# An S5, attention and Fourier step on Trainium2: prologue products moved to GpSimd, a second scan state buffer, and one scratch buffer shared

## The chip, the cores and the metric

One Trainium2 chip with all 8 of its cores. Each core runs the same program on its own tokens, and no core talks to another: a core has 4 prompt sequences of 256 tokens (group "P") and one sample sequence of 1024 tokens (group "S"; cores i and i + 4 have the same one). The metric is the time of one execution in microseconds, that of the slowest core. In the rows PE is TensorE, PEld its weight loads, DVE is VectorE, ACT is ScalarE, POOL is GpSimd and SP is SyncE; a q behind the name (SPq) is the engine's queue of DMA issues.

## What is computed

Two layers. The first mixes the tokens with a bidirectional S5 state space model beside differential attention, the second with a grouped 2-D Fourier transform. Both are modulated by a condition vector and end in a residual and a normalisation. What the change touches is the state space model and the modulation:

```python
def _modulate_input(x, cond, w_mod_l, b_mod_l):
    m = jax.nn.silu(cond.astype(F32)) @ w_mod_l.astype(F32) + b_mod_l.astype(F32)
    shift, scale, gate = jnp.split(m[:, None, :], 3, axis=-1)
    ...

def _s5_bidir(u, lam_re, lam_im, log_dt, b_re, b_im, c_re, c_im, d_skip, h0_re, h0_im):
    ...
    for d in range(2):
        ...
        dt = jnp.exp(log_dt[d].astype(F32))[:, None]
        mag = jnp.exp(lr * dt)
        ar = mag * jnp.cos(li * dt)
        ai = mag * jnp.sin(li * dt)
        ...
        bbr = fr[..., None] * br - fi[..., None] * bi
        bbi = fr[..., None] * bi + fi[..., None] * br
        xr = jnp.einsum('blgn,gpn->blgp', uf, bbr)
        xi = jnp.einsum('blgn,gpn->blgp', uf, bbi)
        ...
        _, _, hr, hi = lax.associative_scan(_ssm_combine, (arb, aib, xr, xi), reverse=(d == 1), axis=1)
        y = y + jnp.einsum('blgp,gnp->blgn', hr, c_re[d].astype(F32)) \
              - jnp.einsum('blgp,gnp->blgn', hi, c_im[d].astype(F32))
```

There are 64 groups of 16 channels and 64 complex states, in two directions.

## The kernel before

The program is written engine by engine. A tracker (`Tracker.add`, L41) takes each instruction in program order with the buffers that it reads and writes, finds the instructions it depends on, and each engine later issues its own instructions in that order, with a wait ahead of an instruction for every semaphore that it needs (L86 to L101). An engine's queue is strictly in order.

**The prologue, `phase0`.** It has a block of its own, at whose end all engines meet. It turns the state space model into matrices for blocks of 8 tokens: tables EP and EN of powers of the complex factor (L268 to L282, VectorE multiplying and ScalarE writing the tables), the input vectors bbr and bbi (L298 to L303), and from them four operands of 128x(64x128): PRb, PIb, Qrb and nQib. Four rounds of 16 groups (L304) make each of them from two products, T1 and T2 (`prod`, L310, 128x2048), and one sum or difference (`comb`, L314; for nQib the instruction of L320). That is 12 instructions in a round and 48 in all, every one on VectorE, one after the other. TensorE then transposes PRb and PIb (L330, copied out by ScalarE at L332), and 16 rounds multiply P with Q on TensorE and mask the results on VectorE (L343 to L355) into Mop. Qrb and nQib are stored to memory (L322, L323), then the transposed operand (L334) and at the end Mop (L356).

**The main block, `Main`.** For each group it computes the modulation (`mod_vectors`, L457), the first layer (`s5_path`, `glu_path`, `attn_path`, `out_proj_postnorm`) and the second one. `mod_vectors` runs once for each layer: the second layer's one is issued between the matmuls and the normalisation of the first layer's output projection. It multiplies 12 pieces of weights (L472) and adds a bias (L474), which comes in six loads of 512 columns to the one buffer brep (L469, on SyncE's queue).

In `s5_path` the state is scanned over the 8-token blocks, for each half of the groups: 32 steps of 4 sequences in group P (tiles 128x256) and 128 steps of one sequence in group S (128x64). A step is four instructions on VectorE, q1 = ar*zz (L635), q2 = ai*zz swapped (L636), st = q1 + q2 (L637) and zz = st + input (L640). `store` (L628) copies each state as bf16 into Sb for the matmuls after the scan: the forward half of the partitions by ScalarE (L630), the backward half by GpSimd (L631). There is one buffer st, so L637 waits for the two copies of the step before. Beside these copies GpSimd issues the weight loads (`wload`, L454).

The scratch tiles tmp0 to tmp3 are shared; tmp2 and tmp3 hold the two attention maps of every other query block (L853, written at L893, read at L900).

Of the kernel before, what the change touches and what calls it, by code (L numbers as in the profile page):

```python
# [143 lines left out]
def phase0(nc, dr, sems):  # L144
    tr = Tracker(sems)
    es = contextlib.ExitStack()
    with es:
# [34 lines left out]
        bt2 = sb("bt2", [128, 64, 16], F32)  # L182
        T1 = sb("T1", [128, 16, 8, 16], F32)
        T2 = sb("T2", [128, 16, 8, 16], F32)
        PRb = sb("PRb", [128, 64, 128], BF16)
        PIb = sb("PIb", [128, 64, 128], BF16)
        Qrb = sb("Qrb", [128, 64, 128], BF16)
# [32 lines left out]
        k = 0  # L220
# [80 lines left out]
        A("dve", lambda e: e.tensor_tensor(out=bt1[:], in0=BI[:], in1=frb, op=ALU.mult), r=["BI", "fr"], w=["bt1"])  # L301
        A("dve", lambda e: e.tensor_tensor(out=bt2[:], in0=BR[:], in1=fib, op=ALU.mult), r=["BR", "fi"], w=["bt2"])
        A("dve", lambda e: e.tensor_tensor(out=bbi[:], in0=bt1[:], in1=bt2[:], op=ALU.add), r=["bt1", "bt2"], w=["bbi"])  # L303
        for gb in range(4):  # L304
            gs = slice(16 * gb, 16 * gb + 16)

            def prod(o, tab, vec, tn, vn, gs=gs):
                a0 = tab[:, gs, :].unsqueeze(3).to_broadcast([128, 16, 8, 16])
                a1 = vec[:, gs, :].unsqueeze(2).to_broadcast([128, 16, 8, 16])
                A("dve", lambda e, o=o, a0=a0, a1=a1: e.tensor_tensor(out=o[:], in0=a0, in1=a1, op=ALU.mult), r=[tn, vn], w=[o.name])  # L310

            def comb(dst, dn, op, gs=gs):
                ov = dst[:, gs, :].rearrange("q g (i m) -> q g i m", m=16)
                A("dve", lambda e, ov=ov, op=op: e.tensor_tensor(out=ov, in0=T1[:], in1=T2[:], op=op), r=[T1.name, T2.name], w=[dn])  # L314
            prod(T1, ENr, bbr, "EN", "bbr"); prod(T2, ENi, bbi, "EN", "bbi"); comb(PRb, "PRb", ALU.subtract)
            prod(T1, ENr, bbi, "EN", "bbi"); prod(T2, ENi, bbr, "EN", "bbr"); comb(PIb, "PIb", ALU.add)
            prod(T1, EPr, CR, "EP", "CR"); prod(T2, EPi, CI, "EP", "CI"); comb(Qrb, "Qrb", ALU.subtract)
            prod(T1, EPr, CI, "EP", "CI"); prod(T2, EPi, CR, "EP", "CR")
            ovq = nQib[:, gs, :].rearrange("q g (i m) -> q g i m", m=16)
            A("dve", lambda e, ovq=ovq: e.scalar_tensor_tensor(out=ovq, in0=T1[:], scalar=-1.0, in1=T2[:], op0=ALU.mult, op1=ALU.subtract),  # L320
              r=[T1.name, T2.name], w=["nQib"])
        A("sp", lambda e: e.dma_start(out=dr["s_opQ"][:, :, 0, :], in_=Qrb[:]), r=["Qrb"], w=["s_opQ0"], dk="s_opQ0")  # L322
        A("sp", lambda e: e.dma_start(out=dr["s_opQ"][:, :, 1, :], in_=nQib[:]), r=["nQib"], w=["s_opQ1"], dk="s_opQ1")  # L323
        k = 0
# [36 lines left out]
class Main:  # L361
# [18 lines left out]
    def alloc(self, es):  # L380
        nc = self.nc

        def sb(name, shape, dt):
            return es.enter_context(nc.sbuf_tensor("m_" + name, shape, dt))

        def ps(name, shape, dt):
            return es.enter_context(nc.psum_tensor("m_" + name, shape, dt))
        self.hT = sb("hT", [128, 8, 1024], BF16)
        self.AB = sb("AB", [128, 16384], BF16)
        self.C = sb("C", [128, 16384], BF16)  # L390
        self.T = sb("T", [128, 16384], BF16)
        self.wr = [sb(f"wr{i}", [128, 2048], BF16) for i in range(6)]
        self.mrep = sb("mrep", [128, 3072], F32)
        self.brep = sb("brep", [128, 512], F32)
        self.lngr = sb("lngr", [128, 1024], F32)
        self.lnbr = sb("lnbr", [128, 1024], F32)
        self.xt = [sb(f"xt{i}", [128, 1024], F32) for i in range(2)]
        self.xn = [sb(f"xn{i}", [128, 1024], F32) for i in range(2)]
        self.hb = [sb(f"hb{i}", [128, 1024], BF16) for i in range(2)]
        self.tmp = [sb(f"tmp{i}", [128, 512], F32) for i in range(4)]  # L400
        self.ost = [sb(f"ost{i}", [128, 1024], F32) for i in range(2)]
        self.stats = [sb(f"stats{i}", [128, 2, 6], F32) for i in range(2)]
        self.mv = [sb(f"mv{i}", [128, 2], F32) for i in range(2)]
# [24 lines left out]
        self.pf = [ps(f"pf{i}", [128, 512], F32) for i in range(6)]
        self.pt = [ps(f"pt{i}", [128, 8, 128], BF16) for i in range(2)]
# [27 lines left out]
    def mod_vectors(self, layer, cond_ap):  # L457
# [5 lines left out]
        for n in range(12):  # L463
            wv, wk = self.wload(dr["wmod"][layer][:, n * 256:(n + 1) * 256], 8, 256)
            pi = self.nxt("pf01", 2)
            p = self.pf[pi]
            if n % 2 == 0:
                nn = n // 2
                A("sp", lambda e, nn=nn: e.dma_start(out=self.brep[:], in_=dr["bmod"][layer][nn * 512:(nn + 1) * 512].partition_broadcast(128)),  # L469
                  w=["brep"], dk="brep")  # L470
            for kt in range(8):
                A("pe", lambda e, kt=kt, p=p, wv=wv: e.matmul(p[:, 0:256], lhsT=self.screp[:, kt, :], rhs=wv[:, kt, :], start=(kt == 0), stop=(kt == 7)),  # L472
                  r=["screp", wk], w=[f"pf{pi}"])
            A("dve", lambda e, n=n, p=p: e.tensor_tensor(out=self.mrep[:, n * 256:(n + 1) * 256], in0=p[:, 0:256],  # L474
                                                         in1=self.brep[:, (n % 2) * 256:(n % 2) * 256 + 256], op=ALU.add),
              r=[f"pf{pi}", "brep"], w=["mrep"])
# [60 lines left out]
    def s5_path(self, grp):  # L537
# [41 lines left out]
        for half in range(2):  # L579
# [37 lines left out]

            def csb(k):
                return cs(NS - 1 - k)
            st = self.st[:, :, :, 0:ns]  # L620
            zz = self.zz[:, :, :, 0:ns]
            zsw = self.zz[:, ::-1, :, 0:ns]
            q1 = self.q1[:, :, :, 0:ns]
# [1 line left out]
            ar = self.a8r[:, :, :, 0:ns]  # L625
            ai = self.a8i[:, :, :, 0:ns]

            def store(k):  # L628
                cf, cb_ = cs(k), csb(k)
                A("act", lambda e, cf=cf: e.activation(out=Sb[0:64, :, :, cf], in_=self.st[0:64, :, :, 0:ns], func=AF.Copy), r=["st"], w=["Sb0"])  # L630
                A("pool", lambda e, cb_=cb_: e.tensor_copy(out=Sb[64:128, :, :, cb_], in_=self.st[64:128, :, :, 0:ns]), r=["st"], w=["Sb1"])  # L631
            store(0)
            A("dve", lambda e, c0=cs(0): e.tensor_tensor(out=zz, in0=st, in1=Xp[:, :, :, c0], op=ALU.add), r=["st", "CX"], w=["zz"])
            for k in range(NS):
                A("dve", lambda e: e.tensor_tensor(out=q1, in0=ar, in1=zz, op=ALU.mult), r=["a8r", "zz"], w=["q1"])  # L635
                A("dve", lambda e: e.tensor_tensor(out=q2, in0=ai, in1=zsw, op=ALU.mult), r=["a8i", "zz"], w=["q2"])  # L636
                A("dve", lambda e: e.tensor_tensor(out=st, in0=q1, in1=q2, op=ALU.add), r=["q1", "q2"], w=["st"])  # L637
                if k < NS - 1:
                    store(k + 1)
                    A("dve", lambda e, cn=cs(k + 1): e.tensor_tensor(out=zz, in0=st, in1=Xp[:, :, :, cn], op=ALU.add), r=["st", "CX"], w=["zz"])  # L640
            if not isS:
                A("act", lambda e, g0=g0: e.activation(out=self.fin[:, :, :, g0:g0 + 32].rearrange("q r s g -> q r g s"),
                                                     in_=self.st[:, :, :, 0:4], func=AF.Copy), r=["st"], w=["fin"])
# [597 lines left out]
```

How the kernel before makes its waits and increments, by code:

```python
    def emit_engine(self, eng, e):  # L85
        waited = {}
        for (oe, emit, deps, token) in self.ops:
            if oe != eng:
                continue
            need = {}
            for (sid, val, sem, inc, deng) in deps:
                if deng == "pe" and eng == "pe":
                    continue
                if sid not in need or need[sid][0] < val:
                    need[sid] = (val, sem)
            for sid, (val, sem) in need.items():
                if waited.get(sid, 0) >= val:
                    continue
                e.wait_ge(sem, val)
                waited[sid] = val
            emit(e).then_inc(token[2], token[3])
# [9 lines left out]
    def final_waits(self, e, tokens):  # L111
        need = {}
        for (sid, val, sem, inc, deng) in tokens:
            if sid not in need or need[sid][0] < val:
                need[sid] = (val, sem)
        for sid, (val, sem) in need.items():
            e.wait_ge(sem, val)
```

## Time and profile before

| | |
|---|---|
| three runs | 4229.7, 4304.3 and 4312.4 us, median 4304.3 us |
| the profiled execution | 4225.8 us |
| its span on the slowest core | 4224.2 us (the eight cores: 4195.2 to 4224.2) |
| busy on that core | PE 1984.6 us (47%), DVE 1431.6 (34%), ACT 1342.4 (32%), POOL 512.3 (12%) |
| prologue | 0 to about 304 us |
| scans of group P | about 516 to 598 and 671 to 753 us |
| scans of group S | about 2224 to 2408 and 2488 to 2673 us |

A row of the page or of an answer names the engine, the line of the kernel, the operation and what it writes from what it reads. Times are in us and durations of one instruction in ns, except in the rows in order of time, where both are in us.

### The profile page before, as it was taken

How to read it: one execution, taken by the hardware profiler on the slowest of the kernel's cores; microseconds unless marked ns; L12 is line 12 of the kernel's file. 1: busy time of each engine (PE TensorE's matmuls, PEld its weight loads, DVE VectorE, ACT ScalarE, POOL GpSimd, SP SyncE). 2: the span in 40 equal slices, each digit the busy share in tenths (PEclk: the TensorE clock that was granted, in tenths of full speed). 3: DMA queues.
4: the chain of work that ended last, by engine and by line, in shares of the span. 5: the costliest groups of instructions: out<-in, count | busy, mean ns of one | idle time of the engine just before them, and what ended most of it. 6: DMA issues, size and time to landing. Idle time of an engine off the chain costs nothing.

```text
span 4224.2 us, 44606 instructions; the slowest of 8 cores (4195.2 to 4224.2 us)
## 1 busy us (share of the span) xinstructions
PE 1984.6 (47%) x13894; PEld 1129.5 (27%) x13894; DVE 1431.6 (34%) x2936; ACT 1342.4 (32%) x2081; POOL 512.3 (12%) x612
## 2 busy tenths in 40 slices
PE   0032410476667138993240010266767750288990
PEld 0021310234336013453130010123323350133470
DVE  2972365322222531113236636322222226010114
ACT  2011456554431123100143353455556402022101
POOL 0000044110001000110003313110000010100110
PEclk9965655687878569996565555589989875699995
DMA  2048100433335352583610010251212262511762
GB/s 25 0 112 123 39 28 23 60 43 45 53 44 70 83 85 20 56 86 80 119 41 8 16 36 1 45 51 15 26 15 31 26 93 85 72 18 11 77 62 75
DMA packets 468600, 210.80 MB, mean 50 GB/s; under 512 B 343184, under 2 KB 443280, under 8 KB 468112
## 3 DMA queue, kind: packets, MB, share of 16 engines
q0 software_dynamic: 343808, 110.38, 25.0%
q1 hardware_dynamic: 116336, 97.04, 8.3%
q8 instruction: 116, 1.90, 0.2%
q10 hardware_dynamic: 8224, 0.52, 0.1%
q14 instruction: 116, 0.95, 0.1%
HBM read 282.29 MB, written 35.98 MB: 75 GB/s over the span
## 4 chain that ended last, share of the span: by engine, by line
PE 39%; DVE 21%; ACT 10%; DMA 10%; issue 9%; DVEq 1%; POOL 1%; SPq 0%; ACTq 0%; POOLq 0%
PE m_pf L936 6%; PE m_pf L1028 5%; PE m_pf L764 4%; PE m_pf L1008 3%; DMA m_brep<-bmod 3%; PE m_pf L984 3%; PE m_pf L1033 3%; DVE m_zz L640 2%; DVE m_q L635 2%; DVE m_st L637 2%; PE m_pf L872 2%; DVE m_stats L485 2%; DVE m_q L636 2%; PE m_pf L905 2%; PE m_pf L558 1%
## 5 line engine op out<-in xcount | busy, mean ns | idle before, releaser
L631 POOL CAST m_T<-m_st 64x64 bf16<-64x64 f32 (+1 forms) x320 | 249.5, 780 | 726.9 <-DVE m_st L637 331.7
L630 ACT ACTIVATE m_T<-m_st 64x64 bf16<-64x64 f32 (+1 forms) x320 | 209.8, 656 | 332.5 <-DVE m_st L637 313.1
L662 PE MATMUL m_pf<-m_T 128*128 128x128 bf16 x256 | 41.9, 308 | 526.2 <-POOL m_T L631 345.2
L936 PE MATMUL m_pf<-m_wr,m_C 128*128 128x128 bf16 x4096 | 232.6, 220 | 10.6 <-DVE m_dummy L522 10.6
L936 PEld LDWEIGHTS m_pf<-m_wr,m_C 128*128 128x128 bf16 x4096 | 232.1, 99 | 14.6 <-issue 14.6
L1028 PE MATMUL m_pf<-m_AB,m_wr 128*128 128x512 bf16 x1024 | 231.4, 379 | 1.6 <-ACT m_AB L1012 1.6
L882 ACT ACTIVATE m_AB<-m_pf 128x512 bf16<-128x512 f32 (+1 forms) x448 | 210.8, 539 | 38.9 <-PE m_pf L872 33.6
L764 PE MATMUL m_pf<-m_hT,m_wr 128*128 128x512 bf16 x768 | 199.5, 418 | 27.8 <-DMA m_wr<-win_e 19.6
L506 PE MATMUL m_pt<-m_identb,m_hb 128*128 128x128 bf16 x256 | 32.4, 306 | 360.6 <-DVE m_hb L502 320.5
L994 DVE CAST m_T<-m_pf 128x512 bf16<-128x512 f32 x64 | 44.3, 692 | 437.1 <-PE m_pf L991 421.2
L472 PE MATMUL m_pf<-m_wr,m_screp 128*128 128x256 bf16 x384 | 73.8, 374 | 237.5 <-DVE m_screp L462 151.8
L662 PEld LDWEIGHTS m_pf<-m_T 128*128 128x128 bf16 x256 | 31.7, 145 | 526.8 <-issue 526.8
L454 POOL DMA_DIRECT2D m_wr<-win_e x88 | 77.6, 887 | 763.8 <-PE m_pf L764 546.1
L984 PE MATMUL m_pf<-m_hT,m_wr 128*128 128x512 bf16 x512 | 117.0, 388 | 105.3 <-DMA m_wr<-win_o 104.0
L872 PE MATMUL m_pf<-m_AB 128*128 128x512 bf16 (+1 forms) x448 | 135.4, 373 | 54.9 <-DVE m_ost L819 45.1
L1008 PE MATMUL m_pf<-m_C,m_T 128*128 128x512 bf16 (+1 forms) x768 | 147.4, 343 | 19.9 <-ACT m_T L996 16.3
L487 ACT ACT_TABLE_LOAD x6 | 7.7, 1283 | 449.0 <-DVE m_mv L486 449.0
L1037 DVE SCALAR_TENSOR_TENSOR m_C<-m_pf,m_bfno,m_tmp 128x512 bf16<-128x512 f32 x64 | 48.1, 751 | 288.0 <-PE m_pf L1028 197.5
L1028 PEld LDWEIGHTS m_pf<-m_AB,m_wr 128*128 128x128 bf16 x1024 | 100.1, 98 | 122.7 <-issue 2.3
L905 PE MATMUL m_pf<-m_tmp,m_onesf 128*128 128x512 f32 x64 | 65.2, 1123 | 140.1 <-DVE m_tmp L902 140.1
L1036 ACT ACTIVATE m_tmp<-m_pf 128x512 f32<-128x512 f32 x64 | 38.2, 597 | 281.6 <-PE m_pf L1033 276.8
L635 DVE TENSOR_TENSOR m_q<-m_a8r,m_zz 128x64 f32<-128x64 f32 (+1 forms) x320 | 115.9, 362 | 34.5 <-DVE m_zz L640 1.7
(260 smaller groups left out, 4153.8 us busy)
## 6 DMA issues: line engine op xcount, KB each, us to landing
m_wr<-wmod POOLq DMA_DIRECT2D x48, 512.0 KB, 10.9
m_wr<-win_e POOLq DMA_DIRECT2D x80, 256.0 KB, 5.7
m_wr<-wfno POOLq DMA_DIRECT2D x32, 512.0 KB, 6.6
m_xt<-xp SPq DMA_DIRECT2D x16, 512.0 KB, 3.9
m_T<-s_opW SPq DMA_DIRECT2D x32, 256.0 KB, 2.6
m_T<-s_opQ SPq DMA_DIRECT2D x32, 256.0 KB, 2.6
m_wr<-wout_e POOLq DMA_DIRECT2D x16, 512.0 KB, 7.8
x1s<-m_ost SPq DMA_DIRECT2D x16, 512.0 KB, 2.9
```

Source lines behind the costliest of these rows:

```text
L630: A("act", lambda e, cf=cf: e.activation(out=Sb[0:64, :, :, cf], in_=self.st[0:64, :, :, 0:ns], func=AF.Copy), r=["st"], w=["Sb0"])
L631: A("pool", lambda e, cb_=cb_: e.tensor_copy(out=Sb[64:128, :, :, cb_], in_=self.st[64:128, :, :, 0:ns]), r=["st"], w=["Sb1"])
L635: A("dve", lambda e: e.tensor_tensor(out=q1, in0=ar, in1=zz, op=ALU.mult), r=["a8r", "zz"], w=["q1"])
L764: A("pe", lambda e, p=p, kt=kt, wv=wv, ts=ts: e.matmul(p[:], lhsT=wv[:, kt, :], rhs=self.hT[:, kt, ts], start=(kt == 0), stop=(kt == 7)), ...
L872: A("pe", lambda e, p2=p2, kbase=kbase, m=m, qoff=qoff, nqs=nqs: e.matmul(p2[:, 0:nqs], lhsT=kT[:, kbase:kbase + 128], rhs=qTm[m][:, q0 + ...
L882: A("act", lambda e, p2=p2, pti=pti, nqs=nqs: e.activation(out=PT[pti][:, 0:nqs], in_=p2[:, 0:nqs], func=AF.Exp, scale=0.125), r=[f"pf{pj} ...
L905: A("pe", lambda e, p2=p2: e.matmul(p2[:, 0:nq], lhsT=self.onesf[:], rhs=t0[:, 0:nq], start=True, stop=True), r=["onesf", "tmp0"], w=[f"pf ...
L936: A("pe", lambda e, p=p, t4=t4, tt=tt, kt=kt, wv=wv: e.matmul(p[:, t4 * 128:(t4 + 1) * 128], lhsT=yT[:, kt, tt * 128:(tt + 1) * 128], rhs= ...
L984: A("pe", lambda e, p=p, kt=kt, kt2=kt2, ts=ts, wv=wv: e.matmul(p[:], lhsT=wv[:, kt, kt2 * 128:(kt2 + 1) * 128], rhs=self.hT[:, kt, ts], s ...
L1008: A("pe", lambda e, p=p, tt=tt, tl=tl, f2=f2, co=co, tab=tab, ks=ks, nk1=nk1, n=n: e.matmul(p[:, 0:nk1], lhsT=ucs[:, tt, co + f2 * 128:co ...
L1028: A("pe", lambda e, p=p, kt=kt, wf=wf, ts=ts: e.matmul(p[:], lhsT=wf[:, kt, :], rhs=mixedT[:, kt, ts], start=(kt == 0), stop=(kt == 15)), ...
L1033: A("pe", lambda e, p2=p2, kt=kt, wz=wz, ts=ts: e.matmul(p2[:], lhsT=wz[:, kt, :], rhs=self.hT[:, kt, ts], start=(kt == 0), stop=(kt == 7) ...
```

## The change

Three edits.

- In the prologue, the 24 products and sums that make Qrb and nQib run on GpSimd, with scratch tiles T3 and T4 of their own; those for PRb and PIb stay on VectorE with T1 and T2. nQib is now a sum of products with negated vectors nCR and nCI, which two new VectorE multiplies make ahead of the rounds.
- In the scan the state alternates between st and a second buffer st2; the last step always writes st.
- The buffer brep is dropped; the bias pieces are loaded to tmp3.

```diff
+        A("dve", lambda e: e.tensor_scalar_mul(out=nCR[:], in0=CR[:], scalar1=-1.0), r=["CR"], w=["nCR"])
+        A("dve", lambda e: e.tensor_scalar_mul(out=nCI[:], in0=CI[:], scalar1=-1.0), r=["CI"], w=["nCI"])
         for gb in range(4):
             gs = slice(16 * gb, 16 * gb + 16)
...
-            prod(T1, EPr, CR, "EP", "CR"); prod(T2, EPi, CI, "EP", "CI"); comb(Qrb, "Qrb", ALU.subtract)
-            prod(T1, EPr, CI, "EP", "CI"); prod(T2, EPi, CR, "EP", "CR")
-            ovq = nQib[:, gs, :].rearrange("q g (i m) -> q g i m", m=16)
-            A("dve", lambda e, ovq=ovq: e.scalar_tensor_tensor(out=ovq, in0=T1[:], scalar=-1.0, in1=T2[:], op0=ALU.mult, op1=ALU.subtract),
-              r=[T1.name, T2.name], w=["nQib"])
+            prod(T3, EPr, CR, "EP", "CR", eng="pool"); prod(T4, EPi, CI, "EP", "CI", eng="pool"); comb(Qrb, "Qrb", ALU.subtract, ta=T3, tb=T4, eng="pool")
+            prod(T3, EPr, nCI, "EP", "nCI", eng="pool"); prod(T4, EPi, nCR, "EP", "nCR", eng="pool"); comb(nQib, "nQib", ALU.add, ta=T3, tb=T4, eng="pool")
...
-        self.brep = sb("brep", [128, 512], F32)
...
+        self.st2 = sb("st2", [128, 2, 32, 4], F32)
...
-                A("sp", lambda e, nn=nn: e.dma_start(out=self.brep[:], in_=dr["bmod"][layer][nn * 512:(nn + 1) * 512].partition_broadcast(128)),
-                  w=["brep"], dk="brep")
+                A("sp", lambda e, nn=nn: e.dma_start(out=self.tmp[3][:], in_=dr["bmod"][layer][nn * 512:(nn + 1) * 512].partition_broadcast(128)),
+                  w=["tmp3"], dk="brep")
...
-            def store(k):
+            def store(k, sbuf, skey):
                 cf, cb_ = cs(k), csb(k)
...
+            cur, curk = self.st, "st"
             for k in range(NS):
+                nxt_, nxtk = (self.st2, "st2") if cur is self.st else (self.st, "st")
+                if k == NS - 1:
+                    nxt_, nxtk = self.st, "st"
...
-                A("dve", lambda e: e.tensor_tensor(out=st, in0=q1, in1=q2, op=ALU.add), r=["q1", "q2"], w=["st"])
+                A("dve", lambda e, nxt_=nxt_: e.tensor_tensor(out=nxt_[:, :, :, 0:ns], in0=q1, in1=q2, op=ALU.add), r=["q1", "q2"], w=[nxtk])
+                cur, curk = nxt_, nxtk
                 if k < NS - 1:
-                    store(k + 1)
+                    store(k + 1, cur, curk)
```

## Rows read from the trace of the kernel before

**Rows 1.** The page, the chain that ended last, share of the span by engine
```profile
PE 39%; DVE 21%; ACT 10%; DMA 10%; issue 9%; DVEq 1%; POOL 1%; SPq 0%; ACTq 0%; POOLq 0%
```
**Rows 2.** The chain in order of time from 60 us: start, length, what; first piece
```profile
304.80 0.06 issue
```
**Rows 3.** Busy time of each engine in stretches of the prologue
```profile
core 3: us, PE busy (x) PEld busy (x) DVE busy (x) ACT busy (x) POOL busy (x), PEclk, DMA share, GB/s
...
96.60:119.10 22.50, 0.00 (x0) 0.00 (x0) 16.25 (x57) 10.08 (x32) 0.00 (x0) 1.00 0.01 2
119.10:231.10 112.00, 16.12 (x129) 12.59 (x130) 108.63 (x49) 16.37 (x16) 0.00 (x0) 1.00 0.05 11
231.10:297.50 66.40, 21.27 (x255) 13.98 (x255) 54.16 (x112) 0.00 (x0) 0.00 (x0) 0.51 0.38 108
```
**Rows 4.** Instructions by line: one of eight forms of L310, and L320 (ns min/median/max)
```profile
L310 DVE TENSOR_TENSOR p_T<-p_EPr,p_CR x4: 2292/2292/2292, 133.1 to 217.1; 128x2048 f32<-128x2048 f32 x4
...
L320 DVE SCALAR_TENSOR_TENSOR p_nQib<-p_T x4: 2292/2292/2293, 144.7 to 228.7; 128x2048 bf16<-128x2048 f32 x4
```
**Rows 5.** End of the products and of the prologue: instructions in time, and line L332
```profile
228.66 2.29 DVE L320 SCALAR_TENSOR_TENSOR p_nQib<-p_T 128x2048 bf16<-128x2048 f32 x1
...
297.47 0.33 SPq L356 DMA_DIRECT2D s_opM<-p_Mop  x1
...
L332 ACT ACTIVATE p_Wop<-p_pW x16: 1023/1023/1024, 211.2 to 229.2; 128x1024 bf16<-128x1024 bf16 x16
```
**Rows 6.** Instructions by line: GpSimd's store copy, both groups
```profile
L631 POOL CAST m_T<-m_st x320: 466/579/1793, 487.0 to 2672.1; 64x64 bf16<-64x64 f32 x128, 64x256 bf16<-64x256 f32 x32
```
**Rows 7.** GpSimd and VectorE in time, start of group P's first scan
```profile
487.05 1.31 POOL L631 CAST m_T<-m_st 64x256 bf16<-64x256 f32 x1 [114.95 <-DVE m_st L614]
518.43 1.79 POOL L631 CAST m_T<-m_st 64x256 bf16<-64x256 f32 x1 [30.07 <-DVE m_st L637]
...
516.87 0.43 DVE L635 TENSOR_TENSOR m_q<-m_a8r,m_zz 128x256 f32<-128x256 f32 x1
...
517.87 0.43 DVE L637 TENSOR_TENSOR m_st<-m_q 128x256 f32<-128x256 f32 x1 [0.24 <-DVE m_q L636]
518.40 0.64 DVE L640 TENSOR_TENSOR m_zz<-m_st,m_C 128x256 f32<-128x256 f32 x1
519.15 0.73 DVE L635 TENSOR_TENSOR m_q<-m_a8r,m_zz 128x256 f32<-128x256 f32 x1
519.80 0.41 DVE L636 TENSOR_TENSOR m_q<-m_a8i,m_zz 128x256 f32<-128x256 f32 x1
```
**Rows 8.** GpSimd and VectorE in time, one step of group S's scan
```profile
2240.12 0.47 POOL L631 CAST m_T<-m_st 64x64 bf16<-64x64 f32 x1 [0.87 <-DVE m_st L637]
...
2240.17 0.37 DVE L640 TENSOR_TENSOR m_zz<-m_st,m_C 128x64 f32<-128x64 f32 x1 [0.18 <-DVE m_st L637]
```
**Rows 9.** Groups by line and shape: busy, mean ns, idle before and its releasers
```profile
L640 DVE TENSOR_TENSOR m_zz<-m_st,m_C 128x64 f32<-128x64 f32 x254 | 69.9, 275 | 27.3 <-DVE m_st L637 1.3
L637 DVE TENSOR_TENSOR m_st<-m_q 128x64 f32<-128x64 f32 x256 | 69.8, 273 | 57.2 <-DVE m_q L636 55.0 <-POOL m_T L631 0.5
...
L637 DVE TENSOR_TENSOR m_st<-m_q 128x256 f32<-128x256 f32 x64 | 27.2, 425 | 14.9 <-POOL m_T L631 13.4 <-DVE m_q L636 1.6
```
**Rows 10.** What L637's engine sat idle for: us, times
```profile
  POOL m_T L631: 13.9, 59
```
**Rows 11.** Second layer's bias in group P: SyncE, VectorE and TensorE in time
```profile
1271.57 122.05 SPq L469 DMA_DIRECT2D m_brep<-bmod  x6
...
1284.33 0.74 DVE L900 SCALAR_TENSOR_TENSOR m_tmp<-m_tmp,m_nlam 128x512 f32<-128x512 f32 x1
...
1358.69 3.72 PE L472 MATMUL m_pf<-m_wr,m_screp 128*128 128x256 bf16 x32 [1.72 <-DVE m_screp L462]
```
**Rows 12.** Instructions by line: a VectorE multiply and add with constants
```profile
L668 DVE TENSOR_SCALAR m_tmp<-m_tmp x32: 426/427/490, 599.0 to 2720.1; 128x512 f32<-128x512 f32 x32
```
**Rows 13.** ScalarE in time: the last write of the table EP
```profile
96.28 0.31 ACT L276 ACTIVATE p_EPi<-p_ci 64x64 f32<-64x64 f32 x1
```

More of the change, by code:

```diff
@@ L169, in phase0 @@
         CI = sb("CI", [128, 64, 16], F32)
+        nCR = sb("nCR", [128, 64, 16], F32)
+        nCI = sb("nCI", [128, 64, 16], F32)
         cin = [sb(f"cin{i}", [128, 2, 64], F32) for i in range(2)]
@@ L184, in phase0 @@
         T2 = sb("T2", [128, 16, 8, 16], F32)
+        T3 = sb("T3", [128, 16, 8, 16], F32)
+        T4 = sb("T4", [128, 16, 8, 16], F32)
         PRb = sb("PRb", [128, 64, 128], BF16)
@@ L303, in phase0, with prod @@
         A("dve", lambda e: e.tensor_tensor(out=bbi[:], in0=bt1[:], in1=bt2[:], op=ALU.add), r=["bt1", "bt2"], w=["bbi"])
+        A("dve", lambda e: e.tensor_scalar_mul(out=nCR[:], in0=CR[:], scalar1=-1.0), r=["CR"], w=["nCR"])
+        A("dve", lambda e: e.tensor_scalar_mul(out=nCI[:], in0=CI[:], scalar1=-1.0), r=["CI"], w=["nCI"])
         for gb in range(4):
             gs = slice(16 * gb, 16 * gb + 16)
-            def prod(o, tab, vec, tn, vn, gs=gs):
+            def prod(o, tab, vec, tn, vn, gs=gs, eng="dve"):
@@ L308, in prod, with comb @@
                 a0 = tab[:, gs, :].unsqueeze(3).to_broadcast([128, 16, 8, 16])
                 a1 = vec[:, gs, :].unsqueeze(2).to_broadcast([128, 16, 8, 16])
-                A("dve", lambda e, o=o, a0=a0, a1=a1: e.tensor_tensor(out=o[:], in0=a0, in1=a1, op=ALU.mult), r=[tn, vn], w=[o.name])
-            def comb(dst, dn, op, gs=gs):
+                A(eng, lambda e, o=o, a0=a0, a1=a1: e.tensor_tensor(out=o[:], in0=a0, in1=a1, op=ALU.mult), r=[tn, vn], w=[o.name])
+            def comb(dst, dn, op, gs=gs, ta=T1, tb=T2, eng="dve"):
@@ L313, in comb @@
                 ov = dst[:, gs, :].rearrange("q g (i m) -> q g i m", m=16)
-                A("dve", lambda e, ov=ov, op=op: e.tensor_tensor(out=ov, in0=T1[:], in1=T2[:], op=op), r=[T1.name, T2.name], w=[dn])
+                A(eng, lambda e, ov=ov, op=op, ta=ta, tb=tb: e.tensor_tensor(out=ov, in0=ta[:], in1=tb[:], op=op), r=[ta.name, tb.name], w=[dn])
             prod(T1, ENr, bbr, "EN", "bbr"); prod(T2, ENi, bbi, "EN", "bbi"); comb(PRb, "PRb", ALU.subtract)
             prod(T1, ENr, bbi, "EN", "bbi"); prod(T2, ENi, bbr, "EN", "bbr"); comb(PIb, "PIb", ALU.add)
-            prod(T1, EPr, CR, "EP", "CR"); prod(T2, EPi, CI, "EP", "CI"); comb(Qrb, "Qrb", ALU.subtract)
@@ L474, in mod_vectors @@
             A("dve", lambda e, n=n, p=p: e.tensor_tensor(out=self.mrep[:, n * 256:(n + 1) * 256], in0=p[:, 0:256],
-                                                         in1=self.brep[:, (n % 2) * 256:(n % 2) * 256 + 256], op=ALU.add),
-              r=[f"pf{pi}", "brep"], w=["mrep"])
+                                                         in1=self.tmp[3][:, (n % 2) * 256:(n % 2) * 256 + 256], op=ALU.add),
+              r=[f"pf{pi}", "tmp3"], w=["mrep"])
         A("dve", lambda e: e.tensor_scalar_add(out=self.mrep[:, 1024:2048], in0=self.mrep[:, 1024:2048], scalar1=1.0), r=["mrep"], w=["mrep"])
@@ L619, in csb @@
                 return cs(NS - 1 - k)
-            st = self.st[:, :, :, 0:ns]
+            stb = [self.st, self.st2]
             zz = self.zz[:, :, :, 0:ns]
@@ L626, in s5_path @@
             ai = self.a8i[:, :, :, 0:ns]
-            def store(k):
+            def store(k, sbuf, skey):
                 cf, cb_ = cs(k), csb(k)
[L630 to L633, printed above, removed]
@@ L634, in s5_path @@
-            for k in range(NS):
+                A("act", lambda e, cf=cf, sbuf=sbuf: e.activation(out=Sb[0:64, :, :, cf], in_=sbuf[0:64, :, :, 0:ns], func=AF.Copy), r=[skey], w=["Sb0"])
+                A("pool", lambda e, cb_=cb_, sbuf=sbuf: e.tensor_copy(out=Sb[64:128, :, :, cb_], in_=sbuf[64:128, :, :, 0:ns]), r=[skey], w=["Sb1"])
+            store(0, self.st, "st")
+            A("dve", lambda e, c0=cs(0): e.tensor_tensor(out=zz, in0=self.st[:, :, :, 0:ns], in1=Xp[:, :, :, c0], op=ALU.add), r=["st", "CX"], w=["zz"])
@@ L635, in s5_path @@
+            cur, curk = self.st, "st"
+            for k in range(NS):
+                nxt_, nxtk = (self.st2, "st2") if cur is self.st else (self.st, "st")
+                if k == NS - 1:
+                    nxt_, nxtk = self.st, "st"
+                    if cur is self.st:
+                        pass
                 A("dve", lambda e: e.tensor_tensor(out=q1, in0=ar, in1=zz, op=ALU.mult), r=["a8r", "zz"], w=["q1"])
                 A("dve", lambda e: e.tensor_tensor(out=q2, in0=ai, in1=zsw, op=ALU.mult), r=["a8i", "zz"], w=["q2"])
-                A("dve", lambda e: e.tensor_tensor(out=st, in0=q1, in1=q2, op=ALU.add), r=["q1", "q2"], w=["st"])
+                A("dve", lambda e, nxt_=nxt_: e.tensor_tensor(out=nxt_[:, :, :, 0:ns], in0=q1, in1=q2, op=ALU.add), r=["q1", "q2"], w=[nxtk])
+                cur, curk = nxt_, nxtk
@@ L638, in s5_path @@
                 if k < NS - 1:
-                    store(k + 1)
-                    A("dve", lambda e, cn=cs(k + 1): e.tensor_tensor(out=zz, in0=st, in1=Xp[:, :, :, cn], op=ALU.add), r=["st", "CX"], w=["zz"])
+                    store(k + 1, cur, curk)
+                    A("dve", lambda e, cn=cs(k + 1), cur=cur: e.tensor_tensor(out=zz, in0=cur[:, :, :, 0:ns], in1=Xp[:, :, :, cn], op=ALU.add), r=[curk, "CX"], w=["zz"])
             if not isS:
```

## The prediction

> **What bounds the kernel now.** I read the page's chain of work first. No engine bounds the whole span: the chain that ended last is split between TensorE, VectorE, ScalarE and DMA [rows 1]. So each edit has to be priced in its own stage. The chain has another limit: it begins at 304.80 us [rows 2], after the prologue (phase0), because all engines meet between the prologue's block and the main one. What the prologue takes is therefore added to the time one for one, whoever is last in it.
>
> The busy time by stretches comes next [rows 3]. From 96.6 to 119.1 us VectorE works in short bursts behind ScalarE. From 119.1 to 231.1 it is busy for 108.63 of 112.0 us, while GpSimd does nothing at all: the 48 products and sums of the four group blocks. Then comes a loop in which VectorE and TensorE alternate, and GpSimd is again idle. In that 112 us stretch VectorE alone sets the pace: 112.0/48 = 2.33 us for one instruction, 2.29 us in its row [rows 4]. The last of the 48 writes nQib at 228.66; the store of the last prologue result leaves at 297.47, 66 us later [rows 5], and none of that moves if nQib moves.
>
> For the scan I read the forms by line, the waits of the state write (L637) and the instructions in time [rows 6 to 10]. For the bias I read the SyncE queue beside the matmuls that need it [rows 11].
>
> **Part 1: 24 of the 48 prologue instructions go to GpSimd.** VectorE loses 24 x 2.33 = 56.0 us. It gains two multiplies by -1 over 128x1024; the nearest row is 128x512 at 0.43 us [rows 12], so each lies between 0.43 and 0.85; I take 0.7 and 1.4 for both. They stand in VectorE's path, ahead of all products. The scale by -1 of the old nQib step costs nothing extra today, so nothing more is saved there.
>
> GpSimd's first product needs EP, complete when ScalarE's last EP write ends (96.28 + 0.31 = 96.6) [rows 13], and CR, which is older. The first three (two products, one sum) can start at 96.6; the fourth needs nCI, after VectorE's old 119.1 plus 1.4. Behind it GpSimd's own queue is in order, and nothing else of GpSimd's is needed until the main block.
>
> If the two engines ran side by side freely, the price of one GpSimd instruction, X, would decide: 21 of them after 120.5 end later than today's 231 as soon as X is above (231 - 120.5)/21 = 5.3 us. But the scan shows that they don't. The GpSimd cast of 64x256 takes 1.31 us at 487.05, with VectorE idle, and 1.79 at 518.43, under VectorE's two-input additions; VectorE's q1 product of 128x256 takes 0.43 us at 516.87 with GpSimd idle and 0.73 at 519.15 with the cast running [rows 7]. In the other group's scan a cast that starts just ahead of VectorE's addition takes 0.47 and the addition 0.37, where the line's mean is 0.275 [rows 8, 9]. So a GpSimd read of SBUF and a VectorE instruction with two SBUF inputs hold each other up, and who is first decides which is late. All 24 products and sums that move, and all 24 that stay, have two inputs in SBUF.
>
> The Trainium skill ("SBUF — State Buffer", section "SBUF: two separate sides") states this as an exclusive lock: whichever of the two starts first has the shared port pair for its whole instruction. The trace agrees on the exclusion, not on the whole instruction: VectorE's q2 at 519.80 takes 0.41 us inside the cast, no longer than q1 undisturbed. By the rule's letter the sum is the one below with X as the whole instruction.
>
> Price of X. No row has a two-input GpSimd instruction. Below: VectorE's own 2.29 us for the shape. Above: the cast's slope, (1.31 - 0.47)/192 elements = 4.4 ns, times 2048 plus 0.2 = 9.2 us, with 0.47 the shortest 64x64 cast [rows 6, 7]; that cast scatters 2-byte results, so it is a ceiling. What matters under exclusion is how long GpSimd keeps VectorE out: q1 was stretched by 0.30 us for a read of 256 elements, 1.17 ns each, so two inputs of 2048 are 4096 x 1.17 = 4.8 us. I take 4.8, an estimate, because it comes from the row in which the hold itself is seen, and keep 2.29 and 9.2 as ends.
>
> The Trainium skill's "GPSIMD Engine Reference", section "Performance versus the Vector engine", gives 4497 ns for a 2048-element fp32 two-input addition; no run here shows it. With 4.5 in place of 4.8 the sum would be 7 us lower.
>
> With exclusion the two engines' work is added, whatever the order: 24 x 4.8 = 115.2 in, 56.0 out, 1.4 in. What GpSimd does while VectorE waits for ScalarE in the 22.5 us before the products is free: VectorE is busy for 16.25 of them [rows 3], so 6.2 at most. Sum: 115.2 - 56.0 + 1.4 - 6.2 = +54.4 us. Transposes of PRb and PIb start with the kept products; ScalarE's last copy of them now starts at 229.2 [rows 5], about when nQib ends. If they slip with the kept products, they stay under nQib's new end.
>
> **Part 2: two scan state buffers.** The state write waits for the two store copies of the step before. The rows give GpSimd 59 such releases, 13.9 us in all [rows 10]; all idle time ahead of L637 is 57.2 + 14.9 = 72.1 us [rows 9]. But the write also needs q2, and at 517.87, with no cast since 488.4, it still stood idle for 0.24 us after q2 [rows 7]; the mean is 72.1/320 = 0.225. The store copies are nearly done when q2 is, and each step still has its waits on two steps ago to issue. So the cover is gone but the next thing late is q2, at the same time. Gain between 0 and, if the gap fell to that of the one-wait zz addition (27.3/254 = 0.107), 72.1 - 320 x 0.107 = 37.9 us. I take 4, near the low end, as 517.87 is the row without the wait. The stretching of q1 by the cast stays: the cast still starts with the addition.
>
> **Part 3: the bias goes into tmp3.** One buffer takes the place of one, and the waits per piece stay. Only the first load of a layer-1 set moves: it was issued at 1271.57; now it waits for tmp3's last attention reader, at 1284.33 + 0.74. Behind it on SyncE stand only the next bias pieces. The first matmul that leads to its use starts at 1358.69 [rows 11], so 73 us of output projection hide it; without that cover it would cost 13.5 us. Cost 0.
>
> **Sum.** The profiled execution took 4225.8 us (span 4224.2 and 1.6 around it), near the lowest of the three runs shown (4229.7, 4304.3, 4312.4) and 78 below their median; the sum is made on its own time: 4225.8 + 54.4 - 4 = 4276 us, +1.2%.
>
> **Rivals.**
> - *Free overlap.* GpSimd and VectorE run side by side because the long streams interleave instead of shutting each other out. Then GpSimd ends at 120.5 + 21 x 4.8 = 221.3, 9.7 before today's 231: 4225.8 - 9.7 - 4 = 4212; with X = 2.29 VectorE's 24 (120.5 + 56 = 176.5) and some 10 us for PIb's eight transpose copies (16 take 211.2 to 230.2 today [rows 5]) bind, 44 earlier: 4225.8 - 44 - 4 = 4178. It decides when VectorE's products stay at 2.29 us and X is under 5.3. For it: q2 ran inside a cast. Against: q1 did not.
> - *Slow GpSimd.* Exclusion and an X near the cast's slope: 9.2 x 24 = 220.8, so 4225.8 + 220.8 - 56.0 + 1.4 - 6.2 - 4 = 4382. Over 2% slower from X = 6.2 on. For it: the only GpSimd rows. Against: they scatter their writes; the products write whole rows.
> - *The scan wait is worth all its idle time.* 37.9 instead of 4, with exclusion: 4242. Against: the 0.24 us at 517.87.
> - *The double buffer does nothing* is within 4 us of the forecast and is counted with it.
>
> **How the numbers follow.** Exclusion with X from 3.8 to 6.2: 0.60, 4252 to 4310. Free overlap: 0.16. Slow GpSimd: 0.18. Scan gain: 0.06. The predicted time is that of the first, 4276. The range goes down to the upper half of free overlap, 4208, and up to X = 8.1, 4356; outside lie about 0.08 on each side. Two per cent, what a measurement of this kernel can tell from no change, is 85 us: faster needs under 4141, below the lowest case worked out here, 0.01; slower is the slow GpSimd case, 0.18; the rest, 0.81, is within.
>
> **What would show it.** Right: 24 GpSimd rows of 128x2048, VectorE's products stretched or spaced to about 7 us, the last prologue store near 352 instead of 297.5, L637's idle still near 0.2 us, the bias wait unchanged. Wrong: products still at 2.29 us while GpSimd runs, X far from 4.8, or L637's idle down to 0.1.

## The result and the profile after

The changed kernel is slower: the ratio to the kernel before is 1.0089, with a 95% interval from 1.0066 to 1.0111, about 38 us on 4226. The medians of all ten runs, 4300.5 us after and 4308.3 before, say otherwise only because on either kernel some runs are disturbed and some 70 to 160 us longer; ratios here come from the undisturbed ones. The profiled execution took 4265.3 us against 4225.8, its span 4263.8 against 4224.2.

All of the difference lies ahead of the main block: the store of the last prologue result leaves at 340.08 us, where it left at 297.47 [rows 5], 42.6 later, and 3.2 of that lie ahead of the last write of the table EP (96.6 and 99.8), which moves by some us from run to run. The first line is the page's head, the next two the busy times of the engines and the chain's shares, as in [rows 1].

```profile
span 4263.8 us, 44611 instructions; the slowest of 8 cores (4227.6 to 4263.8 us)
...
PE 1985.8 (47%) x13894; PEld 1133.5 (27%) x13894; DVE 1463.5 (34%) x2914; ACT 1342.8 (31%) x2081; POOL 646.8 (15%) x636
...
PE 38%; DVE 21%; ACT 11%; DMA 10%; issue 10%; DVEq 1%; SPq 0%; ACTq 0%; POOL 0%; POOLq 0%
```

GpSimd has 24 instructions and 134.5 us more. VectorE has 24 big ones fewer, and is still busy 31.9 us longer: its rows got longer. The busy times in the stretches that answer to those of [rows 3] (columns as there) say where:

```profile
99.75:131.46 31.71, 0.00 (x0) 0.00 (x0) 26.73 (x58) 10.09 (x32) 11.77 (x3) 1.00 0.01 1
131.46:264.39 132.93, 7.94 (x64) 6.28 (x64) 131.37 (x27) 8.19 (x8) 122.89 (x21) 1.00 0.11 25
264.39:340.10 75.71, 28.74 (x320) 19.87 (x320) 54.16 (x113) 8.20 (x8) 0.00 (x0) 0.51 0.20 68
```

The run-up to the products takes 31.7 us where it took 22.5, the products, with the two new multiplies by -1 ahead of them, 132.9 where they took 112.0, and the stretch after them 75.7 where it took 66.4. In the middle one both engines are shown busy nearly all the time, VectorE with 27 instructions where it had 49. Instructions in order of time (start, length, both in us), first GpSimd's, then VectorE's, then the start of the masking:

```profile
99.96 3.66 POOL L316 TENSOR_TENSOR p_T<-p_EPr,p_CR 128x2048 f32<-128x2048 f32 x1 [99.27 <-ACT p_EPi L280]
...
150.77 5.53 POOL L316 TENSOR_TENSOR p_T<-p_EPr,p_CR 128x2048 f32<-128x2048 f32 x1
156.26 5.71 POOL L316 TENSOR_TENSOR p_T<-p_EPi,p_CI 128x2048 f32<-128x2048 f32 x1
162.11 6.36 POOL L320 TENSOR_TENSOR p_Qrb<-p_T 128x2048 bf16<-128x2048 f32 x1
168.61 5.52 POOL L316 TENSOR_TENSOR p_T<-p_EPr,p_nCI 128x2048 f32<-128x2048 f32 x1
...
100.67 3.03 DVE L249 TENSOR_TENSOR p_nr<-p_t 128x64 f32<-128x64 f32 x1 [1.08 <-ACT p_ENr L280]
...
152.70 5.74 DVE L316 TENSOR_TENSOR p_T<-p_ENi,p_bbr 128x2048 f32<-128x2048 f32 x1
158.55 5.56 DVE L320 TENSOR_TENSOR p_PIb<-p_T 128x2048 bf16<-128x2048 f32 x1
164.22 6.40 DVE L316 TENSOR_TENSOR p_T<-p_ENr,p_bbr 128x2048 f32<-128x2048 f32 x1
...
251.27 6.37 POOL L320 TENSOR_TENSOR p_nQib<-p_T 128x2048 bf16<-128x2048 f32 x1
...
262.10 2.29 DVE L320 TENSOR_TENSOR p_PIb<-p_T 128x2048 bf16<-128x2048 f32 x1
265.30 9.21 ACT L335 ACTIVATE p_Wop<-p_pW 128x1024 bf16<-128x1024 bf16 x8 [1.38 <-PE p_pW L333]
274.39 0.69 DVE L352 TENSOR_TENSOR p_T<-p_pMf,p_maskF 128x512 f32<-128x512 f32 x1 [10.00 <-PE p_pMb L349]
```

Two rows of the kernel before, to set beside these: the addition that is the one at 100.67, and the first masking instruction.

```profile
97.50 0.22 DVE L245 TENSOR_TENSOR p_nr<-p_t 128x64 f32<-128x64 f32 x1 [1.08 <-ACT p_ENr L276]
...
231.98 0.69 DVE L349 TENSOR_TENSOR p_T<-p_pMf,p_maskF 128x512 f32<-128x512 f32 x1 [1.02 <-PE p_pMb L346]
```

A GpSimd product takes 3.66 us with little beside it and 5.52 to 5.71 with VectorE's products; VectorE's products and sums take 5.56 to 6.41 where they took 2.29 [rows 4]. Each row contains the wait for the other engine, and the two finish by turns. A short VectorE addition of 0.22 us, caught behind a GpSimd product, lasts 3.03 us (100.67). Three pairs pass from 150.77 to 168.61, in 17.84 us; three VectorE instructions need 7.0 of it, which leaves 10.84, or 3.61 us for each of GpSimd's: its hold, the time by which it keeps VectorE from working. As soon as GpSimd is done, VectorE's last sum takes 2.29 us again. The eight copies of the PIb transposes then run with nothing beside them, and masking begins at 274.39, 10.0 us after that sum has ended; before it was 1.0 us (228.66 + 2.29 to 231.98).

The table counts from the end of the last write of the table EP to the first masking instruction.

| kernel | last EP write ends | masking begins | between |
|---|---|---|---|
| before | 96.6 | 232.0 | 135.4 |
| after | 99.8 | 274.4 | 174.6 |
| parts 2 and 3 alone | 97.2 | 233.0 | 135.8 |
| part 1 alone | 95.0 | 270.5 | 175.5 |
| VectorE's products first | 97.6 | 275.0 | 177.4 |
| bbr and bbi in PSUM | 98.8 | 233.7 | 134.9 |
| the same, balanced | 96.9 | 226.4 | 129.5 |

After minus before is 39.2 us, the difference of the spans (39.6) but for 0.4.

In the scan nothing moved. These are the groups by line and shape (busy, mean ns, idle before) of the state write, which answer to [rows 9]:

```profile
L646 DVE TENSOR_TENSOR m_st<-m_q 128x64 f32<-128x64 f32 x256 | 69.8, 273 | 57.8 <-DVE m_q L645 56.0 <-POOL m_T L634 0.2
...
L646 DVE TENSOR_TENSOR m_st<-m_q 128x256 f32<-128x256 f32 x64 | 27.2, 425 | 14.3 <-POOL m_T L634 11.1 <-DVE m_q L645 2.7
```

57.8 + 14.3 = 72.1 us of idle time, as before to the tenth. The rows still name GpSimd's copy for 11.1 us, though the write no longer needs the latest one: what is left is the wait on the copy before that. In 47 of the 64 steps the trace has three waits ahead of the write, VectorE's own first, each 0.07 us behind the one before, so those on the copies were met when their turn came, and the name is only that of the wait that the profile puts last.

### The profile page after: what moved, and what is told of

Same layout as the page of the kernel before. It is cut to its first block, busy times and chain, and to the rows that moved or that the text cites. A ratio compares the mean times of both kernels' runs of the same rounds, so it can differ in the third digit from the quotient of the medians.

```text
span 4263.8 us, 44611 instructions; the slowest of 8 cores (4227.6 to 4263.8 us)
## 1 busy us (share of the span) xinstructions
PE 1985.8 (47%) x13894; PEld 1133.5 (27%) x13894; DVE 1463.5 (34%) x2914; ACT 1342.8 (31%) x2081; POOL 646.8 (15%) x636
## 4 chain that ended last, share of the span: by engine, by line
PE 38%; DVE 21%; ACT 11%; DMA 10%; issue 10%; DVEq 1%; SPq 0%; ACTq 0%; POOL 0%; POOLq 0%
PE m_pf L946 6%; PE m_pf L1038 5%; PE m_pf L774 3%; PE m_pf L1018 3%; DMA m_tmp<-bmod 3%; PE m_pf L994 3%; PE m_pf L1043 3%; DVE m_zz L650 2%; DVE m_st L646 2%; DVE m_q L644 2%; PE m_pf L882 2%; DVE m_q L645 2%; DVE m_stats L488 2%; PE m_pf L915 2%; PE m_pf L561 1%
## 5 line engine op out<-in xcount | busy, mean ns | idle before, releaser
L946 PE MATMUL m_pf<-m_wr,m_C 128*128 128x128 bf16 x4096 | 235.1, 222 | 10.8 <-DVE m_dummy L525 10.8
```

The lines of the kernel that those rows point to most:

```text
L946: A("pe", lambda e, p=p, t4=t4, tt=tt, kt=kt, wv=wv: e.matmul(p[:, t4 * 128:(t4 + 1) * 128], lhsT=yT[:, kt, tt * 128:(tt + 1) * 128], rhs= ...
```

## The experiments

**e1: parts 2 and 3 alone.** The prologue is that of before (edit against the changed kernel).

```diff
-            prod(T3, EPr, CR, "EP", "CR", eng="pool"); prod(T4, EPi, CI, "EP", "CI", eng="pool"); comb(Qrb, "Qrb", ALU.subtract, ta=T3, tb=T4, eng="pool")
+            prod(T1, EPr, CR, "EP", "CR"); prod(T2, EPi, CI, "EP", "CI"); comb(Qrb, "Qrb", ALU.subtract)
...
```

> Parts 2 and 3 alone (second scan state buffer, bias in tmp3), the prologue as before. Theory: the write of the state was held by the result of q2 and not by the store copies, so its idle time stays near 72 us in 320 steps and the time is that of before, within 4 us. Rival 1: the scan wait was worth something, 4 to 38 us faster. Rival 2: the waits for bias pieces, 143.2 us before and 153.0 after in all, are longer because of tmp3, so this is some 10 us slower than before.

Measured: ratio 0.9975 (0.9944 to 1.0006), no change that can be told. The idle time ahead of the state write is 58.3 + 14.5 = 72.8 us. The waits for bias pieces, in total, times and longest (us), after first and then in this run:

```profile
DVE m_mrep L477 <- DMA m_tmp<-bmod: 153.0, 20, 11.6
```
```profile
DVE m_mrep L474 <- DMA m_tmp<-bmod: 142.5, 19, 11.4
```

With tmp3 they are 142.5 us here, against 143.2 with brep before: the 153.0 of the changed kernel's profile is that execution's own. Theory held; both rivals fall, the first so far as the interval allows (it ends 24 us below and 3 above).

**e2: part 1 alone.** The main block is that of before (edit against the changed kernel).

```diff
+        self.brep = sb("brep", [128, 512], F32)
...
-        self.st2 = sb("st2", [128, 2, 32, 4], F32)
...
```

> Part 1 alone (24 products and sums on GpSimd). Theory: the whole difference of the changed kernel comes from here, about 37 us slower than before (ratio 1.009), with VectorE's kept products at 5.6 to 6.4 us instead of 2.29 and the first masking of Mop near 274 us instead of 232. Rival: part of the difference is in the main block, and this one is clearly less than 37 us slower.

Measured: ratio 1.0095 (1.0059 to 1.0130), the changed kernel's 1.0089 over again; VectorE's kept products and sums take 5.56 us and more while GpSimd works, masking begins at 270.5 and 175.5 us after EP. Theory held, the rival falls: the slowdown is the prologue's.

**e3: VectorE's products first, then GpSimd's.** The two loops are separated, and GpSimd's first product waits for PIb.

```diff
             prod(T1, ENr, bbi, "EN", "bbi"); prod(T2, ENi, bbr, "EN", "bbr"); comb(PIb, "PIb", ALU.add)
-            prod(T3, EPr, CR, "EP", "CR", eng="pool"); ...
+        for gb in range(4):
+            gs = slice(16 * gb, 16 * gb + 16)
...
+            prod(T3, EPr, CR, "EP", "CR", eng="pool", xr=["PIb"]); ...
```

> The changed kernel, with all VectorE products for PRb and PIb in a first loop and GpSimd's first product made to wait for PIb: the two engines no longer work at the same time. Theory (exclusion): the overlap bought nothing, so the products of both engines take their undisturbed times (VectorE 2.29 us; GpSimd 3.5 us for a product and 3.9 for a sum, 87 us for 24) and nQib ends near 266 us. The PIb transposes, which in the changed kernel stand behind the last sum for 10 us, are hidden, so masking begins near 267 instead of 274: some 8 us faster than the changed kernel, about 28 us slower than before. Rival (GpSimd is slow by itself, 5.5 to 6.4 us an instruction, and VectorE is merely slowed by it): 24 of them take 143 us, masking begins near 320, some 45 us slower than the changed kernel.

Measured: ratio 1.0100 (1.0060 to 1.0140), not to be told from the changed kernel's 1.0089. VectorE's last sum, then GpSimd alone, instructions in time:

```profile
174.90 2.29 DVE L320 TENSOR_TENSOR p_PIb<-p_T 128x2048 bf16<-128x2048 f32 x1
...
177.41 3.66 POOL L329 TENSOR_TENSOR p_T<-p_EPr,p_CR 128x2048 f32<-128x2048 f32 x1 [176.71 <-ACT p_Wop L346]
181.03 3.66 POOL L329 TENSOR_TENSOR p_T<-p_EPi,p_CI 128x2048 f32<-128x2048 f32 x1
184.83 4.51 POOL L333 TENSOR_TENSOR p_Qrb<-p_T 128x2048 bf16<-128x2048 f32 x1
189.48 3.66 POOL L329 TENSOR_TENSOR p_T<-p_EPr,p_nCI 128x2048 f32<-128x2048 f32 x1
```

VectorE's products and sums all take 2.28 or 2.29 us. GpSimd starts when the last of them has ended, at 177.19, although the bracket names ScalarE. All sixteen products take 3.66 us and all eight sums 4.49 to 4.51; none takes 5.5. So GpSimd is not slow by itself, and the rival falls. But the theory's number missed too: it said 8 us faster than the changed kernel, and the time between EP and masking is 2.8 us longer. Its price was near the hold of the contended rows (3.61 us), although the first three rows of the changed kernel's GpSimd, 3.66, 3.65 and 4.50 us, stood beside short instructions only; alone, one instruction costs (189.48 - 177.41)/3 = 4.02 us, because the part of a GpSimd instruction in which it does not keep VectorE out (0.4 us of 4.0) is then no longer covered by VectorE. 24 x 0.41 = 9.8 us is what the overlap of the changed kernel buys, out of 56; the tail of 10 us that was taken away is paid back with it.

**e4: bbr and bbi in PSUM.** VectorE's 16 products then have one input in SBUF and one in PSUM; its 8 sums have two in SBUF as before. With that pT becomes a part of pMf, and bbr and bbi are each written in two halves.

```diff
-        bbr = sb("bbr", [128, 64, 16], F32)
-        bbi = sb("bbi", [128, 64, 16], F32)
...
+        pT = pMf[:, 0, :]
+        bbr = ps("bbr", [128, 64, 16], F32)
+        bbi = ps("bbi", [128, 64, 16], F32)
```

> The changed kernel with bbr and bbi kept in PSUM: VectorE's 16 products for PRb and PIb then have one input in SBUF and one in PSUM, its 8 sums still have two in SBUF. Theory (what excludes is two SBUF inputs on VectorE against a GpSimd read of SBUF): the products stay at 2.3 us and only the 8 sums are held up by GpSimd, GpSimd's 21 instructions after the start take 21 x 3.6 plus 8 x 2.3 = 94 us, masking begins near 230 us instead of 274: some 40 us faster than the changed kernel and within 5 us of before. Rival (any two long streams slow each other, wherever the operands are): products stay at 5.6 us and more, and the time is that of the changed kernel.

Measured: ratio 0.9972 (0.9926 to 1.0019), the time of before. VectorE and GpSimd in time:

```profile
152.43 2.29 DVE L320 TENSOR_TENSOR p_T<-p_ENr,p_bbr 128x2048 f32<-128x2048 f32 x1
154.63 2.28 DVE L320 TENSOR_TENSOR p_T<-p_ENi,p_bbi 128x2048 f32<-128x2048 f32 x1
155.99 4.50 POOL L324 TENSOR_TENSOR p_Qrb<-p_T 128x2048 bf16<-128x2048 f32 x1
157.02 5.61 DVE L324 TENSOR_TENSOR p_PRb<-p_T 128x2048 bf16<-128x2048 f32 x1
160.63 5.52 POOL L320 TENSOR_TENSOR p_T<-p_EPr,p_nCI 128x2048 f32<-128x2048 f32 x1
```

Every product of VectorE takes 2.28 or 2.29 us with GpSimd running beside it, and every one of its sums is stretched (4.59 to 5.66). The same engines, the same tables EN and EP, the same lengths: only the second SBUF input is gone. That settles VectorE's side of what excludes. GpSimd's instructions read and write SBUF in every run, so which of the two keeps VectorE out no run shows. It does not make the offload pay: masking begins 134.9 us after EP against 135.4 (134.9 to 135.0 on all eight cores), because GpSimd's 24 instructions are now the longest path (the last ends at 232.4, VectorE's at 212.2).

**e5: before, with VectorE's own wait issued last.** Where an instruction of VectorE waits for several semaphores, the one that its own engine sets comes last; nothing else is changed.

```diff
+            own = {id(x) for x in self.eng_sems[eng]}
+            order = list(need.items())
+            if eng == "dve":
+                order.sort(key=lambda t: t[0] in own)
-            for sid, (val, sem) in need.items():
+            for sid, (val, sem) in order:
```

> The kernel before, with one thing changed: where a VectorE instruction has several waits, the one on VectorE's own earlier instruction is issued last. Theory (the 0.22 us ahead of the state write is q2's completion followed by waits on ScalarE and GpSimd that are already met, each some 0.07 us to issue): in group S the waits on the store copies are issued while q2 runs, the idle time per step falls from 0.22 to about 0.11 us and 256 steps give 29 us; in group P the GpSimd copy ends with q2, so the gap stays near 0.2; some 25 to 30 us faster than before. Rival (the gap is how long q2's result takes to be seen): nothing changes.

**e6: parts 2 and 3 with the same order of waits.** The prologue is that of before (edit against the kernel before).

```diff
+                order.sort(key=lambda t: t[0] in own)
...
+        self.st2 = sb("st2", [128, 2, 32, 4], F32)
```

> Parts 2 and 3 alone, the prologue as before, and VectorE's own wait issued last as in the run beside it. Theory: with two state buffers the waits on the copies are met in group P too, so the idle time ahead of the state write falls to about 0.11 us in all 320 steps, some 35 us in all against before: 8 us more than with one buffer. Rival: as before, nothing changes.

Measured: e5 0.9921 (0.9888 to 0.9955), e6 0.9889 (0.9832 to 0.9945; four runs). The state write, first with one buffer (e5), then with two (e6):

```profile
L641 DVE TENSOR_TENSOR m_st<-m_q 128x64 f32<-128x64 f32 x256 | 69.8, 273 | 28.5 <-DVE m_q L640 2.6 <-POOL m_T L635 0.3
...
L641 DVE TENSOR_TENSOR m_st<-m_q 128x256 f32<-128x256 f32 x64 | 27.2, 425 | 13.6 <-POOL m_T L635 11.4 <-DVE m_q L640 1.9
```
```profile
L647 DVE TENSOR_TENSOR m_st<-m_q 128x64 f32<-128x64 f32 x256 | 69.8, 273 | 27.7 <-DVE m_q L646 2.0
...
L647 DVE TENSOR_TENSOR m_st<-m_q 128x256 f32<-128x256 f32 x64 | 27.2, 425 | 7.0 <-DVE m_q L646 0.5
```

In group S the idle time is halved with either number of buffers (57.2 to 28.5 and 27.7, 0.11 us a step). Both theories held, and the rival, that nothing changes, falls. In group P it stays at 13.6 with one buffer and falls to 7.0 with two. The trace keeps the waits themselves too, as instructions that the views leave out, and they show why. One wait takes 0.07 us. In group S of the kernel before, the state write starts 0.10 us (median) behind the end of q2 where no wait stands behind VectorE's own one (16 of 256 steps), 0.17 us where one does (66) and 0.24 us where two do (174). The order there is that of a Python set (`deps`, L46) and differs from step to step; e5 and e6 make it the first of these in every step.

So the double buffer does what it says, it is worth 7.4 us in the trace (42.1 against 34.7 us of idle time), and it is worth that only once the waits that it makes early are also issued early. In its own form it takes the lateness out of two waits and leaves their issue behind q2. The difference between the two ratios, 0.0032 or some 13 us, lies inside the intervals; the trace, not the times, shows the 7.

**e7: bbr and bbi in PSUM, balanced, with the order of waits.** It is e4 with the order of e5; the last three instructions of nQib go back to VectorE.

```diff
-            prod(T3, EPr, nCI, ...
+            if gb < 3:
+                prod(T3, EPr, nCI, "EP", "nCI", eng="pool"); prod(T4, EPi, nCR, "EP", "nCR", eng="pool"); comb(nQib, "nQib", ALU.add, ta=T3, tb=T4, eng="pool")
+            else:
+                prod(T1, EPr, nCI, "EP", "nCI"); prod(T2, EPi, nCR, "EP", "nCR"); comb(nQib, "nQib", ALU.add)
```

> The changed kernel with bbr and bbi in PSUM, the last three instructions of nQib given back to VectorE, and VectorE's own wait issued last. Theory: VectorE is done with PIb near 212 us and GpSimd with its 21 near 220, so masking begins near 223 us against 232 before, 9 us faster in the prologue, and with the order of waits 40 us or more faster than before. Rival: the prologue gains 9 us and the waits nothing, some 10 us faster.

Measured: ratio 0.9881 (0.9852 to 0.9911), 50 us faster than before and 88 faster than the changed kernel. Masking begins at 226.4, not 223, 129.5 us after EP (on all eight cores): the three instructions given back have two SBUF inputs again, and while GpSimd's last three run the products take 5.57 and 6.59 us. Of the 50 us the prologue has 5.9 and the scan 37.7 (its idle time is 27.7 + 6.7); the 6 that are left lie within the interval. Theory held but for 3 us of the prologue, and the rival falls. The two products, then the state write:

```profile
210.62 5.57 DVE L324 TENSOR_TENSOR p_T<-p_EPr,p_nCI 128x2048 f32<-128x2048 f32 x1
216.11 6.59 DVE L324 TENSOR_TENSOR p_T<-p_EPi,p_nCR 128x2048 f32<-128x2048 f32 x1
```
```profile
L657 DVE TENSOR_TENSOR m_st<-m_q 128x64 f32<-128x64 f32 x256 | 69.8, 273 | 27.7 <-DVE m_q L656 2.0
...
L657 DVE TENSOR_TENSOR m_st<-m_q 128x256 f32<-128x256 f32 x64 | 27.2, 425 | 6.7
```

Whether it beats e6 can't be told from the times; the intervals overlap.

## Why the prediction was right or wrong

The mechanism, that the work of the two engines adds up and the kernel gets slower, held. The step that failed is the price of one GpSimd instruction, X: 4.8 us taken, a hold of 3.61 measured. Two smaller terms failed the other way, the part of GpSimd's work that was taken as free and the transposes that were put at nothing, and the base on which the sum was set made a slowdown look like a gain.

*The size and the direction.* The forecast of 4276 was made on the profiled execution's own time, 4225.8: 50 us, 1.2% slower. The same execution of the changed kernel took 4265.3, 39.5 longer, and the ratio says 0.9%. The mechanism gave the direction. But 4276 set beside the median of 4304 reads as a gain: the base was the failing there. The sum was made on the profiled execution's time, 78 us below the median of the three times shown, so the difference should have been forecast as a ratio to that execution, 1.012.

*Part 1, the exclusion: right.* VectorE's products at 5.74 to 6.42 us beside GpSimd (e2), GpSimd's at 3.66 alone (e3) and VectorE's at 2.29 with one input moved to PSUM (e4) show it. The rival of free overlap is out, and so is the slow GpSimd. The Trainium skill ("SBUF — State Buffer", section "SBUF: two separate sides") names the pair that excludes, two SBUF inputs on VectorE against a GpSimd read of SBUF; e4 agrees on VectorE's side to the instruction.

*The price X: wrong, 4.8 for 3.61 us.* This is the mis-sized term: 24 x 1.19 = 28.6 us too much, and 3.61 lies below even the 3.8 to 6.2 of the main case. The 0.30 us by which a cast stretched q1 [rows 7] was read as the time of 256 element reads and scaled up sixteen times, to 4096 reads. Measured it is 3.61/4096 = 0.88 ns a read, not 1.17. What else the 0.30 us of a cast with another access pattern held no run shows. The Trainium skill's "GPSIMD Engine Reference", section "Performance versus the Vector engine", has 4497 ns for a two-input addition of this length: e3's sums take 4.49 to 4.51 us, its products 3.66.

*The overlap with the run-up: wrong by 4.6 us.* Three GpSimd instructions at the hold need 10.8 us there; the run-up grew by 9.2 (31.7 against 22.5), so 1.6 us were free and not 6.2. The prediction had all of VectorE's idle time, its "at most", as the free time. But most of VectorE's waits for ScalarE there are 0.5 to 0.6 us long, and three short additions that came behind a GpSimd instruction lasted 3.03, 3.70 and 4.53 us instead of 0.22.

*The transposes: wrong by 9.0 us.* "If they slip with the kept products, they stay under nQib's new end" failed. With 21 GpSimd instructions left against 24 of VectorE, taken by turns, VectorE ends last: PIb at 264.4, 6.8 us behind nQib. The cover of PIb's copies was the Q work behind it on VectorE, which is what moved. So masking begins 10.0 us after the last sum instead of 1.0, and the stretch up to the last store, which the prediction had as fixed, grows from 66.4 to 75.7 us. This term was costed at nothing, with its cover named and not checked against the turn-taking.

*The sum by its own terms.* 24 x 3.61 - 56.0 + 1.2 - 1.6 = 30.2 (the 1.2 are the two new multiplies, forecast at 1.4), with 9.0 for the tail 39.2; measured 39.2. The forecast's 54.4 was closer than its terms deserved, by luck: -28.6 of price against +4.6 and +9.0. The last prologue store left at 340.1 us, not near 352.

*Part 2: the gain right (4 forecast, 0 measured), its reason half right.* The prediction said that q2 would be late next at the same time, and it named the waits still to be issued without a price. It is not q2's result that takes 0.22 us. About half of that is the met waits behind it: with the order changed, the gap falls to 0.11. The rival that gave the scan all its idle time, 37.9 us, is what e6 reached (72.1 - 34.7 = 37.4), by another edit. And 517.87, the row without a late copy [rows 7], was the right row for the change and the wrong one for the cause: it too has three waits to issue, VectorE's own first.

*Part 3: right*, at nothing (e1).

## What to carry to other kernels

Before an elementwise instruction goes from VectorE to GpSimd, look at its partner's operands: where VectorE kept instructions with two SBUF inputs, the times added up here, and the offload cost what GpSimd is slower by. With one operand in PSUM they ran side by side. A second buffer takes away a late wait but not the issue of the wait: where an instruction has several, the one on its own engine's newest result belongs last. And when work moves, list what was covered by it, as well as what it covers.

## What the runs showed of the hardware

- A VectorE addition of 128x64, 0.22 us long, took 3.03 us behind a GpSimd product: the wait is inside the row, so a busy engine in the profile can be a waiting one. The sum of VectorE's rows grew by 31.9 us although it lost 24 instructions.
- Under exclusion the engines take turns, one instruction each (17.83 to 17.88 us for three pairs, six rounds one after the other), and GpSimd's hold is 3.61 us of the 4.02 that one instruction costs alone.
- The met waits behind the one that matters cost 0.11 us in the mean step of group S ((57.2 - 28.5)/256): 1.6 of them in the mean, 0.07 us each.
